# Spreading a head pair's VectorE chain over the attention steps, and merging the sample accumulator's adds

## The edit

The chain of a pair had two events on VectorE, at 2 and 3 steps behind the pair's end; now it has five, at 2 to 6 steps: EPB (sums, reciprocals, first scaling), EPB2 (second scaling), EPC (difference), EPC2 (square), EPC3 (sum over the head). EPD and EPE move from 6 and 8 steps to 8 and 10, and the output work of a group starts 12 steps behind its last step, not 9. Events of the chain that are still due when the second head of the next pair ends are given out ahead of that head's copy. A sample piece was added in four operations, each on the 32 partitions of one head; now one operation adds 258 columns on all 128 partitions, `aSm` is twice as wide, and the last scaling picks each head's own half into a new tile `aSo`.

```diff
--- before.py
+++ after.py
@@ -151,7 +151,8 @@
 
 
 
-EP_AFTER = [("EPB", 2), ("EPC", 3), ("EPD", 6), ("EPE", 8)]
+EP_AFTER = [("EPB", 2), ("EPB2", 3), ("EPC", 4), ("EPC2", 5), ("EPC3", 6), ("EPD", 8), ("EPE", 10)]
+EP_CHAIN = ("EPB", "EPB2", "EPC", "EPC2", "EPC3")
 GAP_FILL = 0.45
 
 
@@ -289,7 +290,7 @@
             units = [e for j in sample[:n] for e in j]
             w = merge(w, units) if gi > 0 else w + units
             del sample[:n]
-        back.append((last_of[gi] + 9, place_rows(expand(w), p, q)))
+        back.append((last_of[gi] + 12, place_rows(expand(w), p, q)))
     assert not sample
     back.append((end0 + 20, expand(back_events(0) + [("WC", 0)])))
 
@@ -334,9 +335,12 @@
                 if m < g:
                     return
 
-                old = [d for d in late if d[0][1] <= hd // 2 - 2]
+                def overdue(d):
+                    return d[0][1] <= hd // 2 - 2 or (hd % 2 == 1 and d[0][0] in EP_CHAIN)
+
+                old = [d for d in late if overdue(d)]
                 tl.extend((d[0][0], d[0][1], 0, True, 0.0) for d in sorted(old, key=lambda d: d[1]))
-                late = [d for d in late if d[0][1] > hd // 2 - 2]
+                late = [d for d in late if not overdue(d)]
                 tl.append(("EPA", hd, 0, True, 0.0))
                 if hd % 2 == 1:
                     late += [[(e, hd // 2), w] for e, w in EP_AFTER]
@@ -641,7 +645,8 @@
     kTs = at("kTs", [128, 4, 4, 128])
     scb = at("scb", [128, 512], F32)
     psb = [at("psb%d" % i, [128, 512]) for i in range(2)]
-    aSm = at("aSm", [128, 4, 129], F32)
+    aSm = at("aSm", [128, 4, 258], F32)
+    aSo = at("aSo", [128, 4, 128], F32)
     assert cur[0] <= base + 32768
     cur[0] = base + 49152
     so = at("so", [64, 2, 512], F32)
@@ -1461,19 +1466,23 @@
                 else:
                     dve.wait_ge(S["szero"], 1)
                 dve.wait_ge(gfull[b], c + 1)
-                for h in range(4):
-                    ins = dve.tensor_tensor(aSm[32 * h:32 * h + 32, bb, :], aSm[32 * h:32 * h + 32, bb, :],
-                                            bank[b][32 * h:32 * h + 32, (h % 2) * 129:(h % 2 + 1) * 129], ALU.add)
-                ins.then_inc(gfree[b], 1)
+                dve.tensor_tensor(aSm[:, bb, :], aSm[:, bb, :], bank[b][:, 0:258], ALU.add).then_inc(gfree[b], 1)
                 dve.wait_ge(gfree[b], c + 1)
                 dve.sem_inc(S["sacc"], 1)
             elif kind == "SE":
                 dve.wait_ge(S["sacc"], 20)
-                dve.reciprocal(sst[:, 0:4], aSm[:, :, 128]).then_inc(S["se"], 1)
+                for h in range(4):
+                    own = slice(32 * h, 32 * h + 32)
+                    ins = dve.reciprocal(sst[own, 0:4], aSm[own, :, (h % 2) * 129 + 128])
+                ins.then_inc(S["se"], 1)
                 dve.tensor_scalar(sst[:, 4:8], sst[:, 0:4], coef[:, 0:1], None, ALU.mult)._wait_ge(
                     S["se"], 1).then_inc(S["se"], 1)
-                dve.tensor_tensor(aSm[:, :, 0:128], aSm[:, :, 0:128], bcast(sst[:, 4:8], 128), ALU.mult)._wait_ge(
-                    S["se"], 2).then_inc(S["se"], 1)
+                dve.wait_ge(S["se"], 2)
+                for h in range(4):
+                    own = slice(32 * h, 32 * h + 32)
+                    ins = dve.tensor_tensor(aSo[own, :, :], aSm[own, :, (h % 2) * 129:(h % 2) * 129 + 128],
+                                            bcast(sst[own, 4:8], 128), ALU.mult)
+                ins.then_inc(S["se"], 1)
             elif kind == "SF":
                 dve.wait_ge(S["scrr"], 128)
                 dve.tensor_tensor(osum[:, :], so[:, 0, :], so[:, 1, :], ALU.add).then_inc(S["sfs"], 1)
@@ -1493,7 +1502,7 @@
                 sl = hd % 4
                 dve.tensor_copy(accS[:, 2 * sl:2 * sl + 2, :, :].rearrange("p q s n -> p q (s n)"),
                                 ps[:, 6:8, 0:ACOL])._wait_ge(S["pv"], last_step(hd) + 1).then_inc(S["accev"], 1)
-            elif kind in ("EPB", "EPC", "EPE"):
+            elif kind in EP_CHAIN or kind == "EPE":
                 hp = o
                 e = est[hp % 4]
                 k0 = 4 * (hp % 2)
@@ -1508,13 +1517,16 @@
                                       ALU.mult)._wait_ge(S["ep"], e0 + 2).then_inc(S["ep"], 1)
                     dve.tensor_tensor(acc[:, :, 0, 0:128], acc[:, :, 0, 0:128], bcast(r8[:, :, 0], 128),
                                       ALU.mult).then_inc(S["ep"], 1)
+                elif kind == "EPB2":
                     dve.tensor_tensor(acc[:, :, 1, 0:128], acc[:, :, 1, 0:128], bcast(e[:, 16:20], 128),
                                       ALU.mult)._wait_ge(S["ep"], e0 + 3).then_inc(S["ep"], 1)
                 elif kind == "EPC":
                     dve.tensor_tensor(acc[:, :, 0, 0:128], acc[:, :, 0, 0:128], acc[:, :, 1, 0:128],
                                       ALU.add)._wait_ge(S["ep"], e0 + 5).then_inc(S["ep"], 1)
+                elif kind == "EPC2":
                     dve.tensor_tensor(acc[:, :, 1, 0:128], acc[:, :, 0, 0:128], acc[:, :, 0, 0:128],
                                       ALU.mult)._wait_ge(S["ep"], e0 + 6).then_inc(S["ep"], 1)
+                elif kind == "EPC3":
                     dve.reduce_sum(e[:, 20:24], acc[:, :, 1, 0:128], AX.X)._wait_ge(S["ep"], e0 + 7).then_inc(S["epm"], 1)
                 else:
                     gi = hp // 2
@@ -1817,7 +1829,7 @@
                                  in_=S32s[i][:, :, :]).then_inc(S["gst"], 16)
             elif kind == "SE":
                 sp.wait_ge(S["se"], 3)
-                sp.dma_start(out=sscr, in_=aSm[:, :, 0:128]).then_inc(S["scrw"], 16)
+                sp.dma_start(out=sscr, in_=aSo[:, :, :]).then_inc(S["scrw"], 16)
             elif kind == "SR":
                 sp.wait_ge(S["scrw"], 16)
                 for bb in range(4):
```

## The computation

```python
def diff_attend(q, k, v, q_pos, k_pos, lam, slopes):
    s1 = jnp.einsum('bqhd,bkhd->bhqk', q[..., :DIFF_DH], k[..., :DIFF_DH]) * scale
    s2 = jnp.einsum('bqhd,bkhd->bhqk', q[..., DIFF_DH:], k[..., DIFF_DH:]) * scale
    ...
    p = jax.nn.softmax(s1 + bias, axis=-1) - lam * jax.nn.softmax(s2 + bias, axis=-1)
    return jnp.einsum('bhqk,bkhv->bqhv', p, v.astype(jnp.float32))

def layer_forward(...):
    h = rms(x, g_pre_mix)
    z = h @ w_in
    ...
    o_d = rms(o_d, g_subln) * (1.0 - lam_init)
    o = jnp.concatenate([o_g.reshape(B, T, W_V_G), o_d.reshape(B, T, W_V_D)], axis=-1).astype(x.dtype)
    x = x + rms(o @ w_out, g_post_mix)
    f = rms(x, g_pre_ffn)
    f = jnp.square(jax.nn.relu(f @ w_ff_up)) @ w_ff_down
    x = x + rms(f, g_post_ffn)
```

## Where the time went without the edit

| | before |
|---|---|
| median of 3 runs | 2101.76 us (2097.62 to 2103.6) |
| the profiled execution | 2095.65 us |
| its span, slowest core | 2094.1 us (cores 2086.3 to 2094.1) |
| granted clock | 0.989 to 0.993 of 2.4 GHz |
| PE / ACT / DVE busy | 2005.8 / 1177.4 / 1011.0 us |
| chain that ended last | PE 88%, DVE 4%, ACT 3%, issue 2%, DMA 2% |

### One profiled run, no edit

How to read it: one execution, slowest core, us unless ns; L and a number is a source line. 1 busy time by engine, 2 the same in 40 slices (tenths; PEclk the granted TensorE clock), 3 DMA queues, 4 the chain that set the end, 5 groups by cost and what they waited for, 6 DMA issues and landing times.

```text
span 2094.1 us, 45630 instructions; the slowest of 8 cores (2086.3 to 2094.1 us)
## 1 busy us (share of the span) xinstructions
PE 2005.8 (96%) x16910; PEld 1109.8 (53%) x16910; DVE 1011.0 (48%) x1889; ACT 1177.4 (56%) x2250; POOL 212.7 (10%) x295
## 2 busy tenths in 40 slices
PE   4999999999999999998898999999999999999998
PEld 2666666665666566665455444444444444444444
DVE  3666666665556646666454533333332423332322
ACT  3677777668888898887788432323232323232322
POOL 3232222321011101100000000000000000000000
PEclk9999999999999999999999999999999999999999
DMA  9633333325355555631449724040504050313111
GB/s 290 178 108 109 102 102 102 110 89 122 72 102 102 114 102 114 108 73 62 118 112 185 149 74 102 16 126 16 126 2 119 21 118 24 87 55 86 51 39 46
DMA packets 138740, 200.70 MB, mean 96 GB/s; under 512 B 76896, under 2 KB 97696, under 8 KB 137632
## 3 DMA queue, kind: packets, MB, share of 16 engines
q1 hardware_dynamic: 97680, 162.13, 25.7%
q0 software_dynamic: 40848, 35.66, 12.4%
HBM read 164.39 MB, written 60.49 MB: 107 GB/s over the span
## 4 chain that ended last, share of the span: by engine, by line
PE 88%; DVE 4%; ACT 3%; issue 2%; DMA 2%; SPq 1%; DVEq 0%; ACTq 0%
PE ps L989 22%; PE ps L976 21%; PE ps L963 12%; PE ps L785 10%; PE ps L1007 7%; PE ps L776 5%; PE ps L878 5%; DMA s_S32s<-sg 2%; ACT s_PT L1036 2%; PE ps L1012 1%; PE ps L912 1%; DVE s_accS L1494 1%; PE ps L757 1%; PE ps L889 1%; PE ps L868 0%
## 5 line engine op out<-in xcount | busy, mean ns | idle before, releaser
L1036 ACT ACTIVATE s_PT<-ps,s_k_btab 128x1024 bf16<-128x1024 f32 (+1 forms) x544 | 568.3, 1085 | 97.1 <-PE ps L1007 77.4
L976 PE MATMUL ps<-s_fT,s_Wup 128*128 128x512 bf16 (+1 forms) x2304 | 455.2, 359 | 2.6 <-ACT s_rst L1191 1.3
L989 PE MATMUL ps<-s_Wdn,s_upT 128*128 128x512 bf16 (+1 forms) x2112 | 457.3, 379 | 0.1
L963 PE MATMUL ps<-s_KV,s_PT 128*128 128x130 bf16 x4224 | 340.1, 224 | 21.3 <-DVE s_accS L1494 20.1
L976 PEld LDWEIGHTS ps<-s_fT,s_Wup 128*128 128x128 bf16 x2304 | 209.2, 98 | 245.9 <-issue 5.5
L989 PEld LDWEIGHTS ps<-s_Wdn,s_upT 128*128 128x128 bf16 (+1 forms) x2112 | 207.4, 98 | 248.3
L1191 ACT ACTIVATE s_rst<-ps 128x512 f32<-128x512 f32 (+1 forms) x288 | 158.5, 555 | 283.8 <-PE ps L976 277.3
L963 PEld LDWEIGHTS ps<-s_KV,s_PT 128*128 128x128 bf16 x4224 | 250.8, 99 | 125.7 <-issue 120.1
L1554 DVE TENSOR_TENSOR s_upT<-s_rst 128x512 bf16<-128x512 f32 (+1 forms) x288 | 182.6, 639 | 246.7 <-ACT s_rst L1191 245.8
L785 PE MATMUL ps<-s_Win,s_hT 128*128 128x512 bf16 (+1 forms) x1056 | 245.8, 381 | 5.6 <-POOL s_Win L1611 4.8
L1205 ACT ACTIVATE s_rst<-ps 128x512 f32<-128x512 f32 (+1 forms) x66 | 39.4, 597 | 329.5 <-PE ps L989 329.5
(11 more groups left out here) (168 smaller groups left out, 1791.6 us busy)
## 6 DMA issues: line engine op xcount, KB each, us to landing
s_xin<-xp SPq DMA_DIRECT2D x32, 512.0 KB, 4.0
s_x1r<-x1s SPq DMA_DIRECT2D x32, 512.0 KB, 5.3
s_xres<-x1s SPq DMA_DIRECT2D x32, 512.0 KB, 5.2
yp<-s_yf SPq DMA_DIRECT2D x32, 512.0 KB, 2.9
s_wst<-win SPq DMA_DIRECT2D x5, 2048.0 KB, 27.7
s_xre<-xp SPq DMA_DIRECT2D x19, 512.0 KB, 4.1
x1s<-s_xre SPq DMA_DIRECT2D x19, 512.0 KB, 3.3
kp<-s_kf SPq DMA_DIRECT2D x32, 256.0 KB, 3.7
```

The lines of the kernel that those rows point to most:

```text
L963: ins = pe.matmul(bank[6 + qt][:, s * VW:(s + 1) * VW], lhsT=pt[:, s, q0:q0 + 128], rhs=Vat(h, 2 * m + t), start=m == 0 and t == 0 and s == 0,
L976: ins = pe.matmul(bank[b][:, 0:ntk], lhsT=Wup[:, kc, c_ * 128:(c_ + 1) * 128], rhs=fT[gp % 2][:, kc, 0:ntk], start=kc == 0, stop=kc == 7, ...
L989: ins = pe.matmul(bank[b][0:nt, :], lhsT=upT[:, c_, kk * 128:kk * 128 + nt], rhs=Wdn[c_ // 8][:, c_ % 8, n * 512:(n + 1) * 512], start=c_ ...
L1036: act.activation(out=PT[n % NPT][:, :, 0:w], in_=ps[:, 2 + 2 * sl:4 + 2 * sl, 0:w], func=AF.Exp, bias=C["btab"][:, bi:bi + 1])._wait_ge(S[ ...
```

## Timing with the edit

Run time stayed within half a per cent, up by 0.20%.

| | before | changed |
|---|---|---|
| median | 2099.78 us (20 runs) | 2103.59 us (20 runs) |
| ratio | | 1.0020, 95% interval 1.0010 to 1.0029 |
| profiled execution | 2095.65 us | 2103.66 us |
| its span, slowest core | 2094.1 us | 2102.1 us |
| attention, mean of 8 cores | 709.2 us | 712.5 us |

A forecast was written before the change was run, and what follows sets the result against it. The prediction took TensorE to set the pace, waiting at times on VectorE's in-order queue. Its terms, 7 + 2 + 2 - 3, gave 8 us less: likeliest 2094 us, range 2082 to 2104.

The forecast's parts named there:

- TensorE sets the pace, and VectorE's order costs it time: Whole kernel: TensorE busy 2005.8 of 2094.1 us; its next value product waits until the accumulator copy leaves VectorE's in-order queue.
- Seven microseconds from shorter waits for the accumulator copy and two from those for the transposed outputs (`oT`): Attention: about 8 of 16 copy waits shortened by about 0.9 us, 7 us; about 2 us of the oT waits.
- at most one product of the chain would stand ahead of a copy: VectorE queue in attention: small operations and one product per step, 1.26 us, so a copy comes up to 1.4 us earlier.
- the wait of 3.06 us that served it as the example: Attention: TensorE idled 3.06 us with a chain's difference, square and reduction right ahead of the accumulator copy.
- Merged add, 0.42 us a piece: Sample piece on VectorE: one operation of 0.42 us for 4 x 285 ns, 0.72 us less twenty times.
- two microseconds gained: Merged sample add: of 14 us saved on VectorE, which is not the limit, perhaps 2 us reach TensorE.
- Three microseconds for all that goes against it: Final scaling in four slices (about 2.5 us), chains emptied early in short heads, output work three steps later: 3 us.
- The way to the other side: One- and two-step heads: flushed chain and later root hold accumulator slots, output work left for the end; 2106 us.

## Afterwards

### Why the prediction was wrong: costs as large as the gains

The forecast was 8 us less; the kernel took about 4 us more (ratio 1.0020, interval 1.0010 to 1.0029). The main cause is the rule that empties what is left of a head pair's chain ahead of the second head's accumulator copy. With that rest given out behind the copy, and all else as changed, the kernel took 0.9997 of the time before, 5 us less than the changed one: the first group, of one-step heads, went from 11.89 to 9.11 us and the group of two-step heads from 14.07 to 12.62. The second cause is the later start of the output work, which alone cost 0.18%, 3.8 us. The two are of about the same size, and the timed runs cannot rank them surely. A smaller third one is that a pair's root and gain come two steps later. The merged add alone gained 0.25%, 5 us.

**TensorE sets the pace, and VectorE's order costs it time: right.** The timelines show it both ways. With two products, difference, square and sum of a chain ahead of the copy in the first group TensorE waited 3.32 us; with one product ahead it waited 1.06 us.

**Seven microseconds from shorter waits for the accumulator copy and two from those for the transposed outputs (`oT`): it did not come as a net gain.** Over the whole of attention, on the same core, the wait for the copy grew from 20.4 to 21.5 us and that for `oT` fell from 11.8 to 6.6. The saving exists: with the rest of the chain behind the copy TensorE idled 33.2 us for VectorE instead of 37.9, and with output work, root and gain late, the kernel with the spread chain was 0.36% faster than the one with the whole chain. The forecast reckoned that at most one product of the chain would stand ahead of a copy. It left out that a copy waits for anything in VectorE's queue. At the wait of 3.06 us that served it as the example, a sample add stood ahead of the chain, and the merged add alone brought the wait to 1.97 us; in the changed kernel it is 1.92 us, with the gain of the pair before (1.13 us) in the place of the chain. In the five-step heads a residual product of the output work, 1.28 us behind a root on ScalarE, stood in front of a copy, and TensorE waited 2.16 us where it had waited 0.96; no part of the chain was near.

**Merged add, 0.42 us a piece: right; two microseconds gained: too small.** A piece took 419 ns, and the kernel with this part alone was 5 us faster; about 2 us of that can be seen in the waits for the copy. The number of partitions did not count: the scaling on 32 partitions took 683 ns for 512 elements, and the one on 128 partitions 693 ns. This agrees with the Trainium skill, "VectorE: DVE Perf Modes", section "Why `tensor_reduce` can't reduce along partition axis", by which each of the 128 partition lanes is an independent pipeline. The other side of it is the last scaling in four slices, 2.7 us of VectorE for what took 0.7; the forecast had that.

**Three microseconds for all that goes against it: the step that failed.** It held three things. The slices cost VectorE about what was said. The early emptying cost 4.2 us in the two shortest groups. The forecast knew of it and gave it no sum of its own, though it can be read from the diff: in one-step heads the second head ends two steps behind the pair, so four of the five events are overdue there, where the old list had placed only what was due. The later output work cost 3.8 us alone. It was priced as a few unfilled steps at the start, but the list of filling events is one queue, and a later first event moves most of the following ones by two to four steps. They meet the copies at other places, and six steps instead of three cost 20 us, so the price is not in proportion either. The later root and gain had no place in the 3 us: in the two-step heads the copy now waits for the root on ScalarE and for the gain, 2.89 us where it was 1.87. With root and gain late and nothing emptied early that group took 12.97 us, where it took 11.68 before.

**The clock had no place in the forecast.** TensorE idled no longer for VectorE than before (36.1 us against 37.9), but it spent 42.3 us of attention at 1.2 GHz against 20.5, and attention took 3.3 us more. In the group of five-step heads one program on different cores gives a price: 27.00 us at full clock, 28.53 us with a mean of 0.94, which is 3.4 us at the lower level, and 29.62 us with 0.88. So a microsecond at 1.2 GHz cost about 0.4 us there. For the 21.8 us more of the whole stage that would be up to 9 us, but the stage gives less: 3.3 us longer with 1.8 us less idle for VectorE leaves about 5 us. Both are estimates. The 2.16 us wait in that group was there on all eight cores, and the clock fell during it or right behind it on six; before, the longest wait there was 0.96 us and no core's clock fell. The Trainium skill, "TensorE: Matmul & The Clock Gate", section "What's actually happening", says that a monitor sets the gate by how busy the array has been recently; the rows agree. By it, what counts is also where idle time lies, and not its sum alone.

**The way to the other side was named**, with 2106 us: emptied chains and later roots in the shortest heads, and output work left for the end. The first two are what cost time there. The third is not: the MLP stage behind attention grew by 1.6 us only, and the later output work cost inside attention. That 2106 is near the 2103.59 us measured is in part luck, since no sum in it was worked out. All its conditions were written in the diff.

**What stays open.** The parts don't add up. Merged add, later output work and later root and gain together cost 0.33%, although the first gains 0.25%, the second loses 0.18%, and the third, which was not run alone, shows 1.3 us in the one group where it was seen. Spreading the chain on top of the merged add with the output work early, at 0.9988, is no better than the merged add alone, at 0.9975. Each part shifts what stands in front of what; no run shows a rule for that. Where the other 3 us of the merged add lie is not shown either.

### What to carry to other kernels

Where engines walk through one static list, price a cleanup rule at the shortest case: ask what it puts ahead of the instruction that the pacing engine waits for, and put it behind if it may go there. A change of one start offset moves most of the queue, so time it alone before it is bundled with others; here a bundle hid that one part gained 0.25% while the rest lost 0.45%. Look at all that stands ahead of a wait, not only at the operations that are to be moved. Compare the granted clock of a stage as well as its idle time.

### What was not expected of the hardware

In one group of heads the same list of instructions took 27.00, 28.53 and 29.62 us on three cores, at mean clocks of 1.00, 0.94 and 0.88, with the same wait of 2.16 us on each. An idle time of TensorE of two microseconds can thus cost another one and a half to two and a half behind it, on some cores and not on others, and the kernel's time is that of the slowest core.
